# Key-row stores moved from SyncE's queue to ScalarE's, and one weight tile's low part moved behind a scaling on VectorE

## The diff under test

SyncE keeps the stores of v rows, and from the ninth tile on leaves the k rows out. ScalarE issues the store of a tile's k rows right after its two evictions of that tile, and waits for GpSimd's gain ahead of it. In the last pair, the low part of the fifth weight tile of the output projection is computed at the end of step 7 and not of step 6, so that it comes after the scaling of the samples' sums, which stands at the head of step 7.

```diff
@@ sync
                 sp.wait_ge(d_pv, n0 + 1)
                 load_sv(2 * p + 1)
-                store(NT * p + NT - 1, "k")
...
-                store(z0)
+                store(z0, "v")
...
                 for s in range(2, 5):
-                    store(z0 + s - 1)
+                    store(z0 + s - 1, "v")
...
                 for s in range(5, 7):
-                    store(z0 + s - 1)
+                    store(z0 + s - 1, "v")
...
                 for s in range(7, 9):
-                    store(z0 + s - 1)
+                    store(z0 + s - 1, "v")
@@ scalar
+            def store_k(z):
+
+                p, idx = divmod(z, NT)
+                t = ZT[idx]
+                cols = slice(p * P, (p + 1) * P)
+                r = slice(0, P) if t < NT - 1 else slice(P - NS, P)
+                act.wait_ge(z_k, z + 1)
+                act.dma_start(nk_p[t * P:(t + 1) * P, cols] if t < NT - 1 else scr[0, :, cols],
+                              zrows(z)[r, P:2 * P]).then_inc(k_st[z % 2], 16)
...
                 if turn_at(p, s) is not None:
                     evict(turn_at(p, s), 0)
                     evict(turn_at(p, s), 1)
+                    store_k(turn_at(p, s))
@@ vector
-                    if s in (4, 6):
-                        low(E0 + 3 + (s - 4) // 2)
+                    if s in (4, 7):
+                        low(E0 + 3 + (s - 4) // 3)
```

## What the kernel has to compute

```
z = h @ w_in                        # h = rms_norm(x)
q, k, v, a, g = split(z)
q = rms_norm(q, q_norm_g);  k = rms_norm(k, k_norm_g)     # per head of 64
attn, new_k, new_v = attend(q, k, v)                      # dilated windows; samples read a cache too
c = silu(layer_norm(causal_depthwise_conv31(a * sigmoid(g))))
x = x + concat(attn, c) @ w_out
x = x + (silu(rms_norm(x) @ w_gate) * (rms_norm(x) @ w_up)) @ w_down
```

## Where the time went without the edit

| | |
|---|---|
| time, median of 3 runs | 1244.77 us (1244.62 to 1245.77) |
| profiled execution: time, span | 1246.62 us, 1244.8 us |
| busy: TensorE, VectorE, ScalarE, GpSimd | 1235.6, 848.8, 458.2, 508.3 us |
| granted TensorE clock | 1.0 |
| GpSimd for one tile: power / norm / gain | 1104 / 614 / 458 ns |
| a store of k rows from the two-deep buffer: issue on SyncE's queue, median | 338 ns |
| the same, issue to landing: least, median, most | 1.5, 1.6, 6.4 us |

### One profiled run, no edit

How to read it: one execution, slowest core, us unless ns; L and a number is a source line. 1 busy time by engine, 2 the same in 40 slices (tenths; PEclk the granted TensorE clock), 3 DMA queues, 4 the chain that set the end, 5 groups by cost and what they waited for, 6 DMA issues and landing times.

```text
span 1244.8 us, 26310 instructions
## 1 busy us (share of the span) xinstructions
PE 1235.6 (99%) x9696; PEld 1182.2 (95%) x9696; DVE 848.8 (68%) x1619; ACT 458.2 (37%) x1042; POOL 508.3 (41%) x429
## 2 busy tenths in 40 slices
PE   8999999999999999999999999999999999999999
PEld 8999988888887899999999999999999999999998
DVE  7698898998987756997464646465655464555546
ACT  7212544555456363444232313141323232232320
POOL 0231532332323025326463646454545545545540
PEclk9999999999999999999999999999999999999999
DMA  7324153435238020014342332425151515121213
GB/s 246 81 56 155 37 181 119 131 120 161 96 115 297 29 69 18 1 35 136 103 139 97 101 119 72 146 68 168 57 179 42 194 34 202 34 67 34 67 42 144
DMA packets 60737, 130.47 MB, mean 105 GB/s; under 512 B 15600, under 2 KB 28400, under 8 KB 60144
## 3 DMA queue, kind: packets, MB, share of 16 engines
q1 hardware_dynamic: 55648, 128.90, 31.6%
q10 hardware_dynamic: 5024, 0.68, 0.3%
HBM read 120.09 MB, written 43.28 MB: 131 GB/s over the span
## 4 chain that ended last, share of the span: by engine, by line
PE 95%; DVE 1%; issue 1%; POOL 1%; DMA 1%; ACT 0%; SPq 0%; DVEq 0%; ACTq 0%; POOLq 0%
PE ps L451 28%; PE ps L452 28%; PE ps L453 28%; PE ps L955 2%; PE ps L990 1%; PE ps L924 1%; PE ps L997 1%; PE ps L974 1%; PE ps L920 1%; PE ps L934 1%; DVE uc L1663 1%; PE ps L902 1%; PE ps L1038 1%; DMA xr<-in_xT 1%; DMA out_nk_p<-zst 0%
## 5 line engine op out<-in xcount | busy, mean ns | idle before, releaser
L700 POOL TENSOR_TENSOR ring<-rawf,ring 128x512 fp32r<-128x512 f32 x184 | 244.7, 1349 | 254.0 <-ACT ring L1557 246.4
L2151 DVE TENSOR_TENSOR y<-ps,y 128x362 f32<-128x362 f32 (+1 forms) x264 | 141.0, 535 | 117.6 <-PE ps L453 117.6
L1557 ACT ACTIVATE ring<-rawf 128x512 fp32r<-128x512 f32 x180 | 106.6, 623 | 267.8 <-PE ps L453 174.9
L1663 DVE SCALAR_TENSOR_TENSOR uc<-uc,small 128x1024 f32<-128x1024 f32 x240 | 191.8, 859 | 0.3
L451 PE MATMUL ps<-ah,ring 128*128 128x364 f32 (+1 forms) x528 | 172.7, 327 | 0.0
L452 PE MATMUL ps<-al,ring 128*128 128x364 f32 (+1 forms) x528 | 172.5, 327 | 0.0
L453 PE MATMUL ps<-ah,ring 128*128 128x364 f32 (+1 forms) x528 | 172.2, 326 | 0.0
L452 PE MATMUL ps<-ml_a,ring 128*128 128x272 f32 x384 | 110.9, 289 | 0.0
L453 PE MATMUL ps<-mh_a,ring 128*128 128x272 f32 x384 | 110.8, 288 | 0.0
L452 PE MATMUL ps<-ml_c,ring 128*128 128x272 f32 x384 | 110.6, 288 | 0.0
L453 PE MATMUL ps<-mh_c,ring 128*128 128x272 f32 x384 | 110.6, 288 | 0.0
(11 more groups left out here) (230 smaller groups left out, 3257.7 us busy)
## 6 DMA issues: line engine op xcount, KB each, us to landing
rawf<-in_w_ffn SPq DMA_DIRECT2D x132, 256.0 KB, 2.8
raw<-in_w_stream SPq DMA_DIRECT2D x26, 512.0 KB, 4.7
skt<-in_kT_c SPq DMA_DIRECT2D x32, 384.0 KB, 5.2
sv<-in_v_c SPq DMA_DIRECT2D x32, 384.0 KB, 5.1
xr<-in_xT SPq DMA_DIRECT2D x8, 544.0 KB, 5.4
out_yT<-y SPq DMA_DIRECT2D x7, 544.0 KB, 2.7
y<-in_xT SPq DMA_DIRECT2D x1, 3264.0 KB, 16.6
out_nv_p<-vn SPq DMA_DIRECT2D x32, 64.0 KB, 1.7
```

What stands on the lines that cost most here:

```text
L700: pool.tensor_tensor(ring[:, slot, 1, :], src, ring[:, slot, 0, :].bitcast(F32), ALU.subtract).then_inc(fw_lo, 1)
L1557: act.activation(ring[:, slot_of(j), 0, :], rawf[:, r, :], ACT.Copy).then_inc(fw_hi, 1)
L1663: dve.scalar_tensor_tensor(out=dst, in0=src, scalar=w, in1=dst, op0=ALU.mult, op1=ALU.add).then_inc(s, 1)
L2151: dve.tensor_tensor(y[:, oc, b0:b0 + bn], bank(banks[m % len(banks)], bn), y[:, oc, b0:b0 + bn], ALU.add).then_inc(dn_y, 1)
```

## Timing with the edit

Change in run time: +0.52%.

The changed kernel takes 1251.51 us (median; 1250.42 to 1253.52), against 1244.77 before: ratio 1.0052, 95% interval 1.0041 to 1.0062. It is 6.7 us slower, above the predicted range. The profiled execution took 1250.63 us (span 1248.8 us); that of before, at 1246.62, was 1.85 us above its own median.

A forecast was written before the change was run, and what follows sets the result against it. TensorE, busy 1235.6 of 1244.8 us, was taken to bound the kernel, so only its own waits could be won: 1244.77 - 1.1 (store) - 0.7 (weight tile) + 0.2 (given back) = 1243.2 us, range 1241.5 to 1245.2.

The forecast's parts named there:

- ScalarE's stand: At the k-row stores in 28 steps: ScalarE often waits two microseconds plus 0.34 us issue; its idle time should absorb this.
- the gain from ScalarE's own queue: Store of k rows behind ScalarE's 5.9 us copy wait: lands sooner, perhaps in half the time, winning TensorE 1.1 us.
- The strongest way to the slower side: ScalarE's stand not absorbed: 0.15 us in each of 28 steps reaches TensorE, 1247.4 us; slower by over 0.2% given 0.09.
- The weight tile: VectorE's 1.22 us low part placed behind the samples' scaled sums: TensorE's 0.7 us wait goes, some 0.2 us given back.

## Afterwards

### Why the prediction was wrong

**The cause.** The forecast was 1243.2 us, 1.6 below the kernel before; the outcome, slower by over 0.2%, had been given a chance of 0.09. The move of the stores slowed the kernel by 6.7 us (1251.51 against 1244.77) in two places. About 4.6 us, the main part, come from the last pair of heads. With SyncE's weight loads held until GpSimd's gain, as before the change, the kernel took 1248.85 us, 3.7 above the kernel before; with the loads held and the last two stores given back to SyncE as well it took 1244.21, 1.0 below; and 3.7 + 1.0 is 4.6 by the unrounded medians. About 3.1 us come from weight loads that SyncE issued early: 6.7 less the 3.7 that stay when they are held. The low part that moved behind the scaling gave back its 0.7 us. Two steps of the prediction failed: it put at nothing what the stores' waits had held back on SyncE's queue, and it took ScalarE's stand (its wait) at the stores to be absorbed everywhere, which in one step of the last pair it was not. A third step, the gain from ScalarE's own queue, was sized too large.

**Early loads: not foreseen.** The prediction looked at the stores that left SyncE's queue, and not at what had been waiting behind them. SyncE works in order, and its two waits for the gain of k rows had also held 1.5 MB of weight loads until the store ahead of them had landed. Freed, the loads went out at 236 us instead of 247, 3 us ahead of ScalarE's store, whose landing went from 2.4 to 7.0 us; TensorE stood 1.30 us there and 1.05 one pair later. In the trace these two places put TensorE 2.7 us further behind the kernel before, where the medians say 3.1. Both directions are shown: the loads put ahead of the stores in the kernel before, with no store on ScalarE, cost 9.7 us, and one wait that holds them in the changed kernel took 3.1 us away.

**A queue of its own makes the store land sooner: sized too large.** The prediction was about the store that ScalarE's copy had waited 5.9 us for; it gave it half the time, and TensorE 1.1 us. That store landed after 5.8 us against 6.1, and TensorE's wait behind it went from 1.1 to 0.8 us; with the weight loads held these were 5.5 and 0.5 us. So the term was worth 0.3 us in the changed kernel and 0.6 with the loads held. Over all stores of k rows from the row buffer two tiles deep the median landing rose from 1.6 to 2.4 us. The traces show why the gain is small: with loads on SyncE's queue ahead of them, the first packet of ScalarE's store came some 3.6 us after issue in each of the three pairs (3.70, 3.55 and 3.56), and 0.9 us in the second and third with the weight loads held. From 239.0 to 242.5 us SyncE's queue kept the DMA engines 98.7% busy and ScalarE's, with a store just issued, moved nothing; from 242.5 to 245.0 us the two ran side by side, 161 packets and 144. The queue of its own did help where the backlog was long: in the first pair, behind the same three loads on SyncE's own queue, the store took 8.9 us and TensorE stood 4.5 us, against 5.8 and 0.8. In the other two pairs it did not (7.0 and 7.1 us on ScalarE's queue, 7.2 and 7.1 on SyncE's). The Trainium skill, "DMA: Bandwidth & Descriptors", section "Issuing engines are not separate DMA queues", says that transfers of all issuing engines run on the same 16 DMA engines and interleave; the trace agrees from 242.5 us on. The same page, "Queues, rings and completion order", has each engine take turns between the queues it has work for, packet by packet; the packets side by side from 242.5 us on fit that, but 3.5 us in which 1.34 MB of SyncE's loads ran and none of the 64 KB do not look like turns of single packets. The measurement decides; what held the store in these 3.5 us no run shows.

**ScalarE's stand is absorbed: right, but for one step.** ScalarE did wait some 2.5 us before each of 16 exponentials (40.4 us in all), and its wait for TensorE before the squares fell from 45.8 to 20.3 us. With the wait for the gain alone put into the kernel before, 43.6 us of it, the kernel took 1245.06 us against 1245.18. The strongest way to the slower side, 0.15 us of this in each of 28 steps, was not the way it went. The stand reached TensorE in another way, and in the last pair alone.

**A small shift decided who is first.** In the last pair of heads VectorE scales probabilities while GpSimd subtracts high parts from outputs (128x1088), and before the change the scaling began 60 ns ahead. In the changed kernel ScalarE's cast of a weight tile waited 0.53 us for the gain and the issue of the store ahead of it. VectorE's low part of that tile and the scaling behind it moved by 0.24 us, GpSimd's subtraction, which waits for another of ScalarE's copies, by 0.17 (both counted from ScalarE's last squares). So the scaling came 10 ns behind the subtraction and took 2.57 us and not 0.28, and the next one 2.71 for 0.82; TensorE then stood 0.4, 1.7 and 0.8 us where it had stood 0.6 in all. In all seven traces the start decides. In the kernel before, and in it with the low part moved alone, with the wait for the gain alone, or with the weight loads put first, and in the changed kernel with the loads held and the last two stores given back, the scaling began 60 ns ahead and took 0.28 us. In the changed kernel, and in it with the loads held alone, it began 10 ns or less behind and took 2.6 us. The wait alone, without the 0.34 us of issue, left the scaling ahead. That the store before the last tipped it, and not the last, is read from the trace; the two were given back together. The Trainium skill, "SBUF — State Buffer", section "Who interferes with whom", says that a VectorE scaling in its two-port mode and a GpSimd instruction exclude each other for the whole instruction, and that the order of issue decides who blocks; the trace agrees, 2.57 us of scaling against 2.49 of subtraction, though no view names the mode that the scaling ran in.

**The clock makes the stands dearer.** In the trace of the changed kernel TensorE falls 2.7 us further behind the kernel before in the last pair (from 2.2 to 4.9 us, start against start), and the medians say 4.6. With the loads held the mean granted clock of an execution was below 1.00 in 9 of 10, and with the last two stores given back too in none of 11; the one at 1.00 was the shortest of the 10, 1247.49 us. In the kernel before it was below 1.00 in 3 of 20 on the same chip. In the trace with the loads held it fell to 0.50 (1.2 GHz) 0.4 us behind the stand of 1.7 us, was 0.56 from 386 to 393 us, and TensorE's delay against the kernel before grew there from 0.5 to 3.1 us. In the changed kernel's profiled execution it stayed at 1.00; in the other four it was 0.999, 0.999, 0.997 and 0.997, and the last two were the longest, 1252.31 and 1253.52 us. Where the clock fell in those is not seen, since one execution was traced, so that the clock makes up the rest of the 4.6 us is likely and not shown. The prediction priced a stand by its own length.

**The weight tile: right.** VectorE's low part of 1.22 us moved behind the scaled sums, TensorE's 0.7 us before the turn went, and alone this took 1244.50 us against 1245.18 (interval 0.9985 to 1.0003, so the time alone doesn't prove it).

### What to carry to other kernels

Before an instruction is moved off an engine that works in order, list what its wait had been holding back: the next big load may start earlier, just ahead of a small store that someone waits for, and another queue did not let the store start ahead of it (here some 3.6 us passed). And look along all engines for places where two instructions begin within a few hundred nanoseconds and one of them excludes the other; a shift too small to cost anything itself can change who goes first there, here at some 2 us a time. Where TensorE bounds the kernel, a stand of a microsecond or two can cost more than its length, by the clock.

### What the runs showed of the hardware

- A store of 64 KB on ScalarE's queue, issued 2.8 us behind the first of three loads of 512 KB on SyncE's, had no packet run for 3.5 us, then ran beside the loads and landed after 7.0 us, behind the last of them (issued 237.25, landed 244.89); with the loads held the same store had its first packet after 0.9 us and took 2.0.
- With nine transfers outstanding on SyncE's queue, three loads of 512 KB the last of them, a store of 64 KB on ScalarE's had its first packet after 3.7 us and landed after 5.8, ahead of those three loads; on SyncE's own queue behind the same loads it took 8.9 us.
- VectorE's scaling of 128x128 took 0.28 us when it began 60 ns before GpSimd's subtraction of 128x1088, and 2.57 us when it began 10 ns after it.
- Within a stand of 4.5 us TensorE's granted clock fell to 0.50, and it was back 5.2 us behind the stand. Behind a stand of 1.7 us, which ended at 384.97 us, it was 0.50 from 385.4 to 392.2 us in one traced execution; behind stands of 1.7 and 0.8 us in another it stayed at 1.00.
